# Hybrid encoder block on 8 cores: FF1 split by features instead of by tokens, all transposes on TensorE, one step order from the first block on

## The chip, the cores and the metric

One Trainium2 chip, 8 cores. Each core computes one sequence of the batch of 8 (8192 positions of 1024 channels) with the same program and no traffic between cores. The metric is the device time in microseconds of the slowest core; lower is better. All waits between engines are semaphores written by hand, and each engine runs its own list of instructions in order.

## The reference

One layer, post-norm. Per sequence (s = 8192, d = 1024):

```
proj = x @ w_in                                # 1792 columns: q 512 | k 128 | v 128 | u 512 | v_g 512
attn = softmax(q k^T / 8 - slope*|t-s|, |t-s| <= 128, with a sink logit) v    # 8 query heads, 2 key heads
sgu  = gelu(u) * (W_s @ LN(gelu(v_g)) + b)     # per 128 positions, 8 channel groups
mix  = concat(RMSNorm(attn), RMSNorm(sgu)) @ w_out
x1   = LN1(alpha*x + mix)
out  = LN2(alpha*x1 + relu(x1 @ w_ff1)^2 @ w_ff2)       # w_ff1: 1024x4096, w_ff2: 4096x1024
```

Scores are banded: a block of 128 queries sees its own, the previous and the next block of 128 keys.

## The kernel before

There are three stages.

*Mixing, with a part of FF1 beside it.* A block is 128 positions (64 blocks), one step `t` takes block `t` through the projections and finishes older blocks behind it. The parts on TensorE are `q_part` (four parts of the queries), `kv`, `gu` and `gv` (the two gate projections), `scores(m, j)` for the three key blocks j, `values(m, h)` for the two groups of heads, `spatial` (the gate's mixing over positions) and `mix(m, hf)` (the product with w_out in two halves). VectorE adds the bias to the scores (`biased`, one call for each half of the heads, so six a block), normalizes the gate (`gate_norm`), forms the gate (`gate_gain`, `gate_bias`, `gate`), scales attention and gate (`attn_scale`, `gate_scale`), adds the residual (`mix_add`) and does LN1 (`ln1_stats`, `ln1_mean`, `ln1_centre`, `ln1_scale`). ScalarE takes exponentials, gelus (with a table load before and after), copies and squares. GpSimd computes each reciprocal root as an add and a power of one column (`rsqrt`: `gate_root`, `gate_rms`, `attn_rms`, `ln1_root`), and issues the loads of transposed x, the writing of x1 as bf16 (`x1_half`) and the loads of W1 (`w1_load`). SyncE issues the other DMAs.

A unit `unit(u)` is one FF1 tile: 128 features by 512 tokens, 8 matmuls of 128x512. After it come a relu on ScalarE into `rl`, a square on VectorE (even units, `half`) or ScalarE (odd ones, `square`), and a store of two units to `hsc` in HBM. The first `TE` = 7 steps have an order of their own and no units; from step 7 on units lie between the parts by a table (`SLOTS`), four or five a step, and seven in each of the last three steps. They cover the first half of the tokens and all 4096 features: NU = 256 units.

Transposes: for the first `NPE` = 8 blocks the normalized attention and gate are transposed by TensorE (`mix_transpose`, 8 of 128x128), and by DMA (`mix_turn`) for the rest. x1 goes to HBM as bf16 (`x1h`) and comes back through a transposing DMA, into `x1T` for units (`x1_turn`) or into `xS` for the second stage (`set_load`).

*FF1, second stage.* The second half of the tokens is done by a seven-product scheme. The problem of 1024 tokens by 1024 inputs by 256 features is cut in 2x2x2; seven block products, each of 4 matmuls of 128x512 (`quarter`), take the place of eight. One such round `i` is 28 matmuls; there are NG = 4 groups of tokens by 16 parts p, so NQ = 64 rounds. Sums of weights (`a_sum`, four operations on VectorE, in the first group's rounds) and of tokens (`b_sum`, four operations a group) are needed, and after the products five additions (`add`). The results leave as `hq` to `hsc`, three buffers deep. Beside it the sums of W2 are made: `w2_load`, five GpSimd operations, `w2_store` into `w2x` in HBM, one of 32 pieces a round from round `W2AT` = 14 on.

*FF2* by the same scheme: 32 rounds of 7 products of 16 matmuls (`product`), LN2 and the stores. Its weights replace those of FF1 in SBUF (`w1q`, `ext`) in the last 16 rounds of the second stage, partly cast from the original `w_ff2` (W11 and W22), partly from `w2x`.

The banks of PSUM: 0 transposes and the spatial product, 1 and 2 the projections and mix, 3 and 4 the scores, 5 the values, 6 and 7 the units.

Of the kernel before, what the change touches and what calls it, by code (L numbers as in the profile page):

```python
# [13 lines left out]
D = 1024  # L14
# [11 lines left out]
TE = 7  # L26
NPE = 8
LATE = 7
W2AT = 14
W1AT = {0: (0, 1), 1: (2, 3), 2: (4, 5), 3: (6, 7)}  # L30
SLOTS = {0: (), 1: (1,), 2: (1, 5), 3: (1, 3, 6), 4: (1, 3, 5, 7), 5: (2, 3, 4, 5, 7), 6: (0, 1, 2, 4, 6, 7),
         7: (1, 2, 3, 4, 5, 6, 7), 8: (0, 1, 2, 3, 4, 5, 6, 7)}
# [28 lines left out]
def build_nc(T=SEQ):  # L61
# [3 lines left out]
    STEPS = NB + 3  # L65
    NG = max(3, NJ // 4)
    G0 = NJ // 2 - NG
    NU = 64 * G0
    NQ = NG * 16

# [28 lines left out]
    x1h = nc.dram_tensor("x1h", [T, D], BF16).ap()  # L99
    hsc = nc.dram_tensor("hsc", [NI, 128, 8192], BF16).ap()  # L100
    w2x = nc.dram_tensor("w2x", [8, 128, 5, 2, 512], BF16).ap()
# [20 lines left out]
    MIX0 = M.off  # L122
    w_in_q = M.tile("w_in_q", BF16, [8, 512])
# [3 lines left out]
    IN1 = M.off  # L127
    xT = M.tiles("xT", BF16, [8, 128], 3)
    wsT = M.tile("wsT", BF16, [8, 128])
    biasT = M.tile("biasT", BF16, [3, 1024])  # L130
    LG = M.tile("LG", F32, [512])
    LB = M.tile("LB", F32, [512])
    qz = M.tiles("qz", BF16, [512], 2)
    kT = M.tiles("kT", BF16, [128], 5)
    vaug = M.tile("vaug", BF16, [6, 2, 66])
    gu_sb = M.tile("gu_sb", F32, [512])
    gv_sb = M.tile("gv_sb", F32, [512])
    vn = M.tiles("vn", BF16, [512], 2)
# [1618 lines left out]
```

## Time and profile before

| | before |
|---|---|
| time of the slowest core, median of 3 runs | 2551.22 us (2548.73 to 2563.75) |
| profiled execution, span of the slowest core | 2554.3 us (cores: 2530.8 to 2554.3) |
| TensorE busy | 2416.9 us, 95% |
| VectorE busy | 1843.0 us, 72% |
| ScalarE busy | 1159.8 us, 45% |
| GpSimd busy | 906.8 us, 35% |
| DMA | 401.98 MB, mean 157 GB/s |

In the rows, PE is TensorE, DVE VectorE, ACT ScalarE, POOL GpSimd, SP SyncE. L539 is line 539 of the program. A timeline row gives start, length, engine, line, operation, output<-inputs, tile sizes and how many instructions were merged (x8); in brackets stands the idle time just before it and what ended it. Matmuls overlap, so the time that a group takes is read from the start of one row to the start of the next.

### The profile page before, as it was taken

The page shows a single profiled execution, that of the slowest core. Times are in us where ns is not written, and L with a number is a line of the kernel's source. Part 1 is how long each engine was busy: PE and PEld are TensorE (multiplying, and loading weights), DVE is VectorE, ACT ScalarE, POOL GpSimd, SP SyncE. Part 2 cuts the span into 40 slices and gives each one's busy share as a digit, 9 for nine tenths or more (in the row PEclk, how much of TensorE's full clock was granted, in tenths as well). Part 3 has the DMA queues.
Part 4 walks back from the last instruction along what each step waited for, and adds up shares of the span by engine and source line. Part 5 has one row for each costly group of instructions (what it writes and reads, how often), then busy time and mean ns, then how long its engine had stood idle before and what let it go on. Part 6 is the DMA issues. An engine that isn't in the chain of part 4 may idle for free.

```text
span 2554.3 us, 49571 instructions; the slowest of 8 cores (2530.8 to 2554.3 us)
## 1 busy us (share of the span) xinstructions
PE 2416.9 (95%) x15020; PEld 1187.8 (47%) x15020; DVE 1843.0 (72%) x3151; ACT 1159.8 (45%) x2067; POOL 906.8 (35%) x1139
## 2 busy tenths in 40 slices
PE   3679999999999999999999999988999999999998
PEld 2445555555555555555544434333444444444443
DVE  3667788888888888888878766655666666666656
ACT  3546666666666666666656656654101001001000
POOL 1422222222222222222210255521555555555554
PEclk7789999999999999999999999999999999999999
DMA  9975575654556466565454599998445445455452
GB/s 258 134 143 118 124 146 117 143 127 121 136 132 138 119 127 144 121 143 127 117 143 110 131 235 224 228 242 231 168 167 185 168 175 182 162 185 181 154 193 99
DMA packets 314916, 401.98 MB, mean 157 GB/s; under 512 B 141408, under 2 KB 247904, under 8 KB 305568
## 3 DMA queue, kind: packets, MB, share of 16 engines
q1 hardware_dynamic: 267808, 248.32, 35.5%
q0 software_dynamic: 30032, 56.64, 14.0%
q10 hardware_dynamic: 16816, 93.85, 11.2%
q8 instruction: 127, 2.08, 0.4%
q14 instruction: 133, 1.09, 0.2%
HBM read 235.42 MB, written 161.48 MB: 155 GB/s over the span
## 4 chain that ended last, share of the span: by engine, by line
PE 80%; DMA 5%; DVE 4%; issue 4%; SPq 3%; POOL 2%; ACT 1%; DVEq 0%; POOLq 0%; ACTq 0%
PE psum L668 30%; PE psum L556 15%; PE psum L539 9%; PE psum L621 7%; PE psum L422 4%; PE psum L464 4%; PE psum L452 4%; DMA w2st<-w_ff 3%; PE psum L477 2%; PE psum L487 2%; POOL w2o L1463 1%; DMA hsc<-hq 1%; SPq L1581 1%; PE psum L437 1%; PE psum L439 1%
## 5 line engine op out<-in xcount | busy, mean ns | idle before, releaser
L556 PE MATMUL psum<-x1T,w1q 128*128 128x512 bf16 x2048 | 482.7, 380 | 0.0
L1382 POOL TENSOR_SCALAR stats<-stats 128x1 f32<-128x1 f32 x320 | 102.2, 319 | 1045.1 <-ACT sgu_n L798 365.6
L668 PE MATMUL psum<-w1q,hT 128*128 128x512 bf16 x1984 | 445.6, 380 | 3.3 <-DMA w1q<-w_ff 3.3
L920 ACT ACTIVATE x1r<-x1r,stats 128x1024 f32<-128x1024 f32 x62 | 77.0, 1243 | 682.5 <-DVE stats L1323 667.9
L750 ACT ACTIVATE pT<-sS 128x512 bf16<-128x512 f32 x380 | 235.8, 622 | 240.6 <-DVE sS L950 240.3
L668 PE MATMUL psum<-ext,hT 128*128 128x512 bf16 x1536 | 342.0, 379 | 0.0
L1308 DVE SCALAR_TENSOR_TENSOR x1r<-psum,x1r 128x512 f32<-128x512 f32 x320 | 208.6, 685 | 152.1 <-PE psum L668 150.5
L668 PEld LDWEIGHTS psum<-w1q,hT 128*128 128x128 bf16 x1984 | 194.5, 98 | 238.8 <-issue 5.9
L950 DVE SCALAR_TENSOR_TENSOR sS<-psum,biasT 128x512 f32<-128x512 f32 x380 | 253.8, 683 | 70.4 <-PE psum L477 36.5
L621 PE MATMUL psum<-xS,w1q 128*128 128x512 bf16 x1024 | 260.5, 383 | 32.0 <-DVE u L1262 18.8
L556 PEld LDWEIGHTS psum<-x1T,w1q 128*128 128x128 bf16 x2048 | 185.0, 98 | 214.5 <-issue 27.9
L1384 POOL TENSOR_TENSOR stats<-stats 128x1 f32<-128x1 f32 x320 | 255.5, 798 | 48.6 <-POOL stats L1382 1.3
L539 PE MATMUL psum<-w_out_bf,mixT 128*128 128x512 bf16 x1024 | 238.5, 387 | 0.0
L668 PEld LDWEIGHTS psum<-ext,hT 128*128 128x128 bf16 x1536 | 150.3, 98 | 181.2
L1495 POOL TENSOR_TENSOR x1r<-x1r,G 128x1024 f32<-128x1024 f32 x62 | 170.2, 2744 | 112.9 <-ACT x1r L920 112.9
L733 ACT ACTIVATE rl<-psum 128x512 f32<-128x512 f32 x256 | 150.8, 589 | 115.6 <-PE psum L556 110.1
L621 PE MATMUL psum<-xS,ext 128*128 128x512 bf16 x768 | 198.7, 381 | 0.0
L1463 POOL TENSOR_TENSOR w2o<-w2st 128x256 bf16<-128x256 f32 x160 | 116.0, 758 | 203.6 <-DMA w2st<-w_ff 203.5
L621 PEld LDWEIGHTS psum<-xS,w1q 128*128 128x128 bf16 x1024 | 97.7, 98 | 164.1 <-issue 54.8
L723 ACT ACT_TABLE_LOAD x129 | 165.5, 1283 | 3.6 <-DVE vaug L981 1.3
L422 PE MATMUL psum<-xT,w_in_q 128*128 128x128 bf16 x2048 | 139.4, 224 | 14.7 <-ACT w_in_q L756 14.7
L539 PEld LDWEIGHTS psum<-w_out_bf,mixT 128*128 128x128 bf16 x1024 | 97.4, 99 | 113.8 <-issue 11.9
(123 smaller groups left out, 3387.3 us busy)
## 6 DMA issues: line engine op xcount, KB each, us to landing
hT<-hsc ACTq DMA_DIRECT2D x60, 1024.0 KB, 7.6
ybuf<-x SPq DMA_DIRECT2D x64, 512.0 KB, 5.3
x1s<-ybuf SPq DMA_DIRECT2D x64, 512.0 KB, 2.9
hsc<-hst SPq DMA_DIRECT2D x128, 256.0 KB, 2.9
hsc<-hq SPq DMA_DIRECT2D x64, 512.0 KB, 7.4
out<-x1r SPq DMA_DIRECT2D x31, 1024.0 KB, 4.0
x1r<-x1s ACTq DMA_DIRECT2D x29, 1024.0 KB, 6.2
xT<-xt POOLq DMA_DIRECT2D x64, 256.0 KB, 5.8
```

Of the source, the lines that this page charges most:

```text
L422: ins = e.matmul(psQ(b)[:, ic * 128:(ic + 1) * 128], lhsT=w_in_q[:, c, ic * 128:(ic + 1) * 128], rhs=xT[b % 3][:, c, :], start=(c == 0), s ...
L539: ins = e.matmul(ps, lhsT=mixT[m % 2][:, c, :], rhs=w_out_bf[:, c, hf * 512:(hf + 1) * 512], start=(c == 0), stop=(c == 7))
L556: ins = e.matmul(psH[u % 2], lhsT=w1q[fc // 4][:, c, (fc % 4) * 128:(fc % 4 + 1) * 128], rhs=x1T[j % 2][:, c, :], start=(c == 0), stop=(c ...
L621: ins = e.matmul(bank(4 * (i % 2) + z), lhsT=lhs[:, c, :], rhs=rhs[:, c, :], start=(c == 0 and not onto), stop=(c == 3), skip_group_check= ...
L668: ins = e.matmul(ps, lhsT=lhs[:, kc, :], rhs=w2s(kc, w), start=(kc == 0 and not onto), stop=(kc == 15), skip_group_check=onto)
L723: e.activation(out=wscr[:, 1:2], in_=wscr[:, 0:1], func=func).then_inc(warm_a, 1)
L733: e.activation(out=rl[u % 2], in_=psH[u % 2], func=AF.Relu).then_inc(relu_a, 1)
L750: e.activation(out=p_slot(m, j, h), in_=sS[h], func=AF.Exp).then_inc(exp_a, 1)
L950: e.scalar_tensor_tensor(out=sS[h], in0=psS[h], scalar=0.125, in1=biasT[:, j, h * 512:(h + 1) * 512], op0=ALU.mult, op1=ALU.add).then_inc( ...
L1308: e.scalar_tensor_tensor(out=place[c], in0=bank((5 * i + k) % 8), scalar=sign / ALPHA, in1=place[c], op0=ALU.mult, op1=ALU.add).then_inc(y ...
L1384: e.tensor_tensor(out=dst, in0=dst, in1=mhalf, op=ALU.pow).then_inc(done, 1)
L1495: e.tensor_tensor(out=y, in0=y, in1=G2, op=ALU.mult).then_inc(g2_p, 1)
```

## The change

- FF1 is split by features. All tokens take the first 8 of 32 feature tiles as units (NU = 128, exactly two a step, from step 7 to step 70), and the other 24 as rounds of the seven-product scheme: NG = 8 groups of 1024 tokens by NP = 12 parts, NQ = 96 rounds.
- All transposes are TensorE's: `mix_transpose` for every block, and `x1_transpose` for x1, which comes by an SBUF to SBUF casting DMA (`x1b`). ScalarE copies both out of PSUM (`mix_copy`, `x1_copy`). x1 goes to HBM already transposed (`x1t`), and `set_load` is a plain load.
- One order of the step from t = 0 on; the last steps (STEPS = NB + 10) hold the units that are left, the token sums of the first group and two weight sums.
- `biased` and `expo` are one instruction for all heads. Several tiles (`gu_sb`, `gv_sb`, `sgu_f`, `attn_f`, `pT`) have two buffers. The squares are divided the same way, but the even unit's is ScalarE's and the odd one's VectorE's. The copy of the queries is ScalarE's throughout.
- The gate's bias and product (`gate_bias`, `gate`) are in the vector function; they are there before the change too.
- W11 and W22 are cast from `w_ff2` to `w2x` by GpSimd's DMAs in steps 12 to 26 (`w2_cast`); the sums of W2 are made one piece every two rounds, rounds 2 to 64. Only half of W1 is loaded at the start, the rest (`w1_load(4)` to `(7)`) after the last projection, as its place is now that of `w_in`.
- Token sums and the first FF2 sums are cut in halves, one half a round.

```diff
+NP = 12
+P0 = 4
+W1AT = {3: (0,), 4: (1,), 5: (2,), 6: (3,)}
-    NG = max(3, NJ // 4)
-    NU = 64 * G0
-    NQ = NG * 16
+    NG = T // 1024
+    STEPS = NB + 10
+    NU = 8 * NJ
+    NQ = NG * NP
...
+    def unit_at(b, k):
+        u = 2 * (b - 3) + k
+        return u if 0 <= u < NU else None
...
+        def x1_transpose(r):
+            e.wait_ge(x1b_in[r % 2], 16 * (r // 2 + 1))
+            if r + 1 < NB:
+                e.wait_ge(mixcp_a, r + 2)
...
+            for c in range(8):
+                ins = e.transpose(psT[:, c, :], x1b[r % 2][:, c * 128:(c + 1) * 128], ident)
+            ins.then_inc(tx_mm, 1)
...
+        # TensorE
+        for t in range(STEPS):
+            queries(t)
             kv(t)
+            spatial(t - 1)
+            unit(unit_at(t - 4, 0))
+            scores(t, 0)
+            mix_transpose(t - 2)
+            unit(unit_at(t - 4, 1))
+            scores(t - 1, 2)
+            mix(t - 2, 0)
+            mix(t - 2, 1)
             gu(t)
+            values(t - 1, 0)
             gv(t)
             scores(t, 1)
+            x1_transpose(t - 3)
+            values(t - 1, 1)
...
+        # ScalarE
+        for t in range(STEPS):
+            keys(t); queries(t); expo(t - 1, 1); mix_copy(t - 2); expo(t, 0); vals(t)
+            relu(unit_at(t - 4, 0)); square(unit_at(t - 4, 0)); relu(unit_at(t - 4, 1))
+            gate_squares(t - 1); expo(t - 1, 2); gelus(t); x1_copy(t - 3); attn_squares(t - 1)
...
+        # VectorE
+        for t in range(STEPS):
+            attn_rec(t - 2, 1); attn_out(t - 2, 1); gate_norm(t - 1); biased(t - 1, 1)
+            gate_gain(t - 1); attn_scale(t - 2); gate_bias(t - 1); biased(t, 0)
+            ln1_scale(t - 3); gate(t - 1); biased(t - 1, 2); mix_add(t - 2, 0)
+            half(unit_at(t - 4, 1)); mix_add(t - 2, 1); ln1_stats(t - 2); ln1_mean(t - 2)
+            attn_den(t - 1, 0); ln1_centre(t - 2); attn_rec(t - 1, 0); attn_out(t - 1, 0)
+            gate_stats(t); gate_mean(t); attn_den(t - 1, 1); gate_scale(t - 1)
+            if NB + 3 <= t < NB + 7:
+                b_sum(0, 2 * (t - NB - 3))
+                b_sum(0, 2 * (t - NB - 3) + 1)
+            if t in (NB + 6, NB + 7):
+                a_sum(P0 + t - NB - 6)
...
+        # GpSimd
+        for t in range(NB + 3):
+            x_load(t + 2 if t >= 1 else NB)
+            gate_rms(t - 1); ln1_root(t - 2); gate_root(t); attn_rms(t - 1); x1_half(t - 2)
+            for q in W1AT.get(t, ()):
                 w1_load(q)
+            if 12 <= t < 28 and t % 2 == 0:
+                w2_cast((t - 12) // 2)
+            if t == NB + 1:
+                w1_load(4)
+        for q in range(5, 8):
+            w1_load(q)
...
+        # SyncE
+        for t in range(STEPS):
+            store(unit_at(t - 5, 1))
+            y_load(t if t >= 4 else NB)
+            x1_store(t - 3)
+            if t >= 8 and (t - 8) % 4 == 0 and (t - 8) // 4 < NJ:
+                x1t_store((t - 8) // 4)
...
+            if t == NB + 3:
...
+                set_load(0, 2)
+                set_load(0, 3)
```

(Calls that the source has one to a line are joined here by semicolons.)

## Rows read from the trace of the kernel before

**Rows 1.** Seven stretches: length, each engine's busy time, granted clock, DMA share, GB/s.

```profile
0.00:174.43 174.43, 102.47 (x798) 60.27 (x799) 97.42 (x190) 80.88 (x140) 50.54 (x98) 0.76 0.90 187
174.43:1291.50 1117.07, 1096.68 (x8629) 583.12 (x8627) 926.77 (x1714) 718.35 (x1380) 294.71 (x570) 1.00 0.57 129
1291.50:1338.00 46.50, 44.41 (x219) 20.15 (x219) 31.65 (x51) 21.13 (x37) 8.20 (x12) 1.00 0.60 150
1338.00:1440.00 102.00, 97.72 (x443) 42.28 (x444) 86.54 (x157) 62.69 (x108) 0.00 (x0) 1.00 0.40 100
1440.00:1640.00 200.00, 186.50 (x849) 81.16 (x848) 129.03 (x188) 123.12 (x212) 107.50 (x150) 1.00 1.01 226
1640.00:1766.20 126.20, 113.53 (x503) 49.89 (x502) 78.80 (x115) 74.15 (x126) 30.91 (x52) 0.93 0.84 219
1766.20:2554.30 788.10, 775.58 (x3585) 350.95 (x3583) 492.80 (x740) 79.46 (x66) 414.91 (x258) 0.99 0.50 172
```

**Rows 2.** TensorE's timeline, one steady step.

```profile
788.06 0.61 PE L422 MATMUL psum<-xT,w_in_q 128*128 128x128 bf16 x8
...
790.38 1.89 PE L556 MATMUL psum<-x1T,w1q 128*128 128x512 bf16 x8
792.11 0.61 PE L437 MATMUL psum<-xT,w_in_kv 128*128 128x128 bf16 x8
...
793.00 1.89 PE L452 MATMUL psum<-w_in_gu,xT 128*128 128x512 bf16 x8
794.73 1.89 PE L464 MATMUL psum<-w_in_gv,xT 128*128 128x512 bf16 x8
...
803.58 0.53 PE L487 MATMUL psum<-vaug,pT 128*128 128x65 bf16 x12
803.95 3.62 PE L539 MATMUL psum<-w_out_bf,mixT 128*128 128x512 bf16 x16
807.40 0.61 PE L422 MATMUL psum<-xT,w_in_q 128*128 128x128 bf16 x8
```

**Rows 3.** TensorE's timeline, transposes of an early block and what follows.

```profile
201.72 0.39 PE L512 MATMUL psum<-ident,attn_n 128*128 128x128 bf16 x4
...
202.17 1.89 PE L556 MATMUL psum<-x1T,w1q 128*128 128x512 bf16 x8
```

**Rows 4.** TensorE's timeline, first query products of steps 3, 6 and 7.

```profile
92.00 1.95 PE L422 MATMUL psum<-xT,w_in_q 128*128 128x128 bf16 x32
...
153.95 1.95 PE L422 MATMUL psum<-xT,w_in_q 128*128 128x128 bf16 x32
...
174.43 1.95 PE L422 MATMUL psum<-xT,w_in_q 128*128 128x128 bf16 x32
```

**Rows 5.** Groups by line, 92 to 600 us: busy us, mean ns, idle.

```profile
L942 DVE TENSOR_TENSOR hst<-rl 128x512 bf16<-128x512 f32 x46 | 31.6, 688 | 2.2 <-ACT rl L733 2.1
...
L790 ACT ACTIVATE mixT<-psum 128x1024 bf16<-128x1024 bf16 x7 | 7.1, 1011 | 0.0
```

**Rows 6.** GpSimd's timeline, roots of LN1 and of the gate.

```profile
794.53 1.32 POOL L1384 TENSOR_TENSOR stats<-stats 128x1 f32<-128x1 f32 x1
...
799.56 0.22 POOL L1382 TENSOR_SCALAR stats<-stats 128x1 f32<-128x1 f32 x1 [0.58 <-DVE stats L1046]
799.92 0.57 POOL L1384 TENSOR_TENSOR stats<-stats 128x1 f32<-128x1 f32 x1
```

**Rows 7.** DMA issues: count, KB each, median us from issue to landing.

```profile
x1h<-ybuf POOLq DMA_DIRECT2D x64, 256.0 KB, 4.6
```

**Rows 8.** TensorE's timeline, starts of rounds in the FF1 stage.

```profile
1360.25 2.08 PE L621 MATMUL psum<-xS,w1q 128*128 128x512 bf16 x8
...
1366.48 2.08 PE L621 MATMUL psum<-xS,w1q 128*128 128x512 bf16 x8
...
1418.70 1.02 PE L621 MATMUL psum<-xS,w1q 128*128 128x512 bf16 x4 [1.17 <-DVE u L1262]
...
1426.07 1.02 PE L621 MATMUL psum<-xS,w1q 128*128 128x512 bf16 x4 [1.17 <-DVE u L1262]
```

More of the change, by code:

```diff
@@ L443, in gu @@
         def gu(b):
+            if not live(b):
+                return
             if b == 0:
@@ L455, in gv @@
         def gv(b):
+            if not live(b):
+                return
             if b == 0:
@@ L1018, in vector, with ln1_stats @@
         e.wait_ge(lb_d, 8)
-        def ln1_stats(m, hf):
-            e.wait_ge(madd_d, 2 * m + hf + 1)
-            e.bn_stats(out=st12[m % 2][:, hf * 6:hf * 6 + 6], in_=ybuf[m % 3][:, hf * 512:(hf + 1) * 512]).then_inc(bn1_d, 1)
+        def ln1_stats(m):
+            if not live(m):
+                return
+            for hf in range(2):
+                e.wait_ge(madd_d, 2 * m + hf + 1)
+                e.bn_stats(out=st12[m % 2][:, hf * 6:hf * 6 + 6], in_=ybuf[m % 4][:, hf * 512:(hf + 1) * 512]).then_inc(bn1_d, 1)
         def ln1_mean(m):
+            if not live(m):
+                return
             e.wait_ge(bn1_d, 2 * m + 2)
@@ new lines, in b_sum @@
+                    e.wait_ge(tr_mm, NB)
+                elif g >= 2:
+                    e.wait_ge(p_mm, 7 * NP * (g - 1))
+            if k == 1:
+                e.wait_ge(bs_d, 8 * g + half + 1)
+            elif k == 3:
+                e.wait_ge(bs_d, 8 * g + half + 3)
+            o, a, b = ((t1, b12, b11), (t2, b22, t1), (b12, b22, b12), (t4, b21, t2))[k]
+            h = slice(2 * half, 2 * half + 2)
+            e.tensor_tensor(out=o[:, h, :], in0=a[:, h, :], in1=b[:, h, :], op=ALU.subtract).then_inc(bs_d, 1)
@@ L1254, in h_sums, with h_first @@
                 e.tensor_tensor(out=o, in0=a, in1=b, op=op).then_inc(hs_d, 1)
+        def h_first(n):
+            k, half = divmod(n, 2)
+            h = slice(8 * half, 8 * half + 8)
+            lo, hi = hT[0]
+            a11, a21, a12, a22 = lo[:, h, 0:128], lo[:, h, 128:256], hi[:, h, 0:128], hi[:, h, 128:256]
+            s5, s1, s2 = hS[0]
+            if n == 0:
+                for z in range(2):
+                    e.wait_ge(hT_in[z], hT_need(0))
+                e.wait_ge(p_mm, 7 * (NQ - NP))
+            o, a, b, op = ((s5[:, h, :], a11, a12, ALU.add), (s1[:, h, :], a11, a22, ALU.add), (a12, a12, a22, ALU.subtract),
+                           (s2[:, h, :], a21, a22, ALU.add), (a21, a21, a11, ALU.subtract))[k]
+            ins = e.tensor_tensor(out=o, in0=a, in1=b, op=op)
+            if half:
+                ins.then_inc(hs_d, 1)
         for i in range(NQ):
-            g, p = divmod(i, 16)
+            g, k = divmod(i, NP)
             b = 4 * (i % 2)
@@ L1395, in w1_load, with w2_cast @@
                             ).then_inc(w1_in[q], 16)
+        def w2_cast(k):
+            w = W11 if k < 4 else W22
+            src = w_ff2[k].rearrange("p (q c h n) -> p q c h n", q=2, c=2, h=2)[:, :, :, k // 4, :]
+            for q in range(2):
+                e.dma_start(out=w2x[2 * (k % 4) + q, :, w], in_=src[:, q]).then_inc(w2c_out, 16)
         e.iota(tmpA[:, 0:128], [[1, 128]], base=0, channel_multiplier=-1,
```

1084 lines of the change are left out of this document (451 added, 633 removed).

## Prediction, written before the changed kernel was built or run

> **What bounds the kernel now.** I read the stretches first. The kernel is a mixing stage with a slice of FF1 beside it, an FF1 stage by seven products, and an FF2 stage. TensorE is busy 1096.68 of 1117.07 us in the steady mixing steps, 775.58 of 788.10 in FF2, but only 102.47 of the first 174.43 and 397.75 of the 428.2 of the FF1 stage [rows 1]. So the end is set by TensorE's amount of work, plus two leaks: the start, where its clock is granted at 0.76 (a mix of the 1.2 and 2.4 GHz levels), and the FF1 stage's 200 us in which the DMA share is 1.01 while W2 is combined [rows 1]. The steady step comes next: one step is 19.34 us from the first query product to the next [rows 2]. VectorE works 926.77/57 = 16.3 us of a step [rows 1], ScalarE 12.6. Hence a change that takes TensorE work out of a step gains until VectorE, or a loop of waits, ends last.
>
> **Prices.** A unit (8 matmuls of 512 columns) takes 792.11 - 790.38 = 1.73 us, so 0.216 a matmul. kv takes 0.89, gu 1.73, the four heads' values 0.37, mix 3.45 [rows 2]. The 32 query matmuls take about 1.8 (2.32 up to the unit, less a pair of scores, about 0.5). Eight transposes take 202.17 - 201.72 = 0.45 us, 56 ns from one start to the next [rows 3].
>
> **Work on TensorE.** Before, half of the tokens take 256 plain units (2048 matmuls) and the other half 64 rounds of 28 (1792). After, all tokens take 8 of 32 feature tiles plainly (128 units, 1024 matmuls) and the rest in 8 x 12 = 96 rounds (2688). That is 128 matmuls fewer, -27.7 us. Against it stand 16 transposes a block for all 64 blocks, where there were 8 for the first 8 blocks: +960 x 56 ns = +54 us. By TensorE's work alone the change loses 26 us; any gain must come out of idle time.
>
> Four transposes span 0.39 us at starts 56 ns apart, so one lasts 0.39 - 3 x 0.056 = 0.22, and successive ones overlap [rows 3]. The Trainium skill (VectorE: DVE Perf Modes, The three transpose paths) gives 390 ns for a 128x128 transpose on TensorE against 1309 ns in the DMA crossbar. Taken one after the other, 960 would add 374 us by the page; this is a rival below, and the row speaks against it.
>
> **Stage by stage, against the profiled 2554.3 us.**
>
> *Start, seven steps, 174.43 us.* Steps 3 to 5 take (153.95 - 92.00)/3 = 20.65 us each, the next 20.48 [rows 4]; yet their TensorE work is about 12: 1.8 + 0.89 + 1.73 x 2 + scores about 1 + 0.45 + 0.74 + 0.25 + 3.45. The old order puts scores, exponentials, values and gate in a row behind the projections. The new one uses a block's scores a step later and lets gate and values of block t-1 run beside queries and kv of block t. I walked the new order with the prices above: TensorE still waits for the queries' copy (0.9), for the scaled attention (0.8) and for the first biased scores (1.3), and while it idles the clock may fall, as it does now (1.5). 12 + 0.45 + 4.5 is about 17; I take 16.5 for steps 3 to 6. Step 0 can overlap the projections of block 1 with its own gate, and step 1 loses its serial tail, while the cast of w_out stays: step 3 starts at about 81 instead of 92. Together 81 + 66 = 147, a gain of 27; bounds 15 and 35. W1 loads are halved here, so the DMA share of 0.90 falls.
>
> *Steady steps.* 57 of them from 174.43 to 1291.5, with 235 units. Less the 7 extra units that is (1117.07 - 12.1)/57 = 19.38 for four units. Two units go (-3.46) and two groups of eight transposes come (+0.90): 16.82 if every present wait stays. The lower end has none of them: 1.8 + 0.89 + 0.23 + 2 x 1.73 + 3 x 0.42 + 0.90 + 3.45 + 2 x 1.73 + 0.74 = 16.2. VectorE: one square fewer (0.6 of its 0.688 [rows 5] before the next starts) and one query copy fewer (0.6), moved to ScalarE; three pairs of bias additions become one each, whose bodies stay. 16.3 - 1.2 = 15.1 us. ScalarE: two relus and one square fewer (-1.6), the query copy +0.5, and two copies of transposes at 1.011 each [rows 5] (+1.9 net of overlap): 12.6 + 0.8 = 13.4. So TensorE remains the longest, by 1.1 us over VectorE.
>
> The question is the waits. Three loops, walked with these durations from the start of queries(t):
> - gate. gv ends at 15.04, ScalarE's gelu 0.8, statistics 0.7 + 0.3, the root on GpSimd 0.24 + 0.36 + 0.57 [rows 6], the normalization 0.65, with 0.2 of handovers: 18.9 - 16.2 = 2.7 in the next step, and spatial(t-1) stands at 2.68. No slack.
> - attention. Values end at 16.2; sum, reciprocal and product until 1.9 of the next step, squares until 2.9, root until 4.3, scale until 4.9, and the transposes stand at 5.1.
> - x1. ln1_scale ends at 7.8, the DMA to x1b is issued 0.6 later and lands after 4.6 [rows 7]: 13.0, and its transposes stand at 15.4. 2.4 us of cover; without it every later landing is paid in full.
> With two loops at zero slack I take 16.45, between 16.2 and 16.8: 57 x 16.45 = 938 us, a gain of 179.
>
> The row shows that a root is 0.57 us alone, but 1.32 when VectorE centres a row with two SBUF inputs [rows 6]; the root of the gate now falls beside the scaling of the gate, which has one. The Trainium skill (GPSIMD Engine Reference, Specifications) says that GpSimd's SBUF interface is shared with VectorE and contends with instructions of two SBUF inputs or in a 2-port mode; the trace agrees for two inputs. What it would cost here is the second rival.
>
> *Tail, 46.5 us.* Work: two mixes, 14 units (6 of blocks under way, 8 of the last group) 24.2, three groups of x1 transposes, two of mix: about 34.5. Waits: the last two x1b copies cannot be covered. mix(63), then add, statistics, root, centre, scale (about 4.8) and DMA 0.6 + 4.6, with only 3.5 us of units and one transpose beside it; walked, it leaves about 11 us idle, plus 1.3 for the last copy. The differences of the first token group (eight halves of 0.6) run in the last units, whose set_load is issued only there and shares the queues with 8 MB of W1: 4 us late. With the clock's fall 3 more: 55, a loss of 8.5; bounds 0 and 20.
>
> *FF1 stage, 428.2 us.* A round is 28 x 0.216 = 6.05 us when TensorE sets it. With the four weight sums in it VectorE sets it at 1366.48 - 1360.25 = 6.23; with a token difference of 1.22 more, at 7.37 [rows 8]. After: 96 x 6.05 = 581. Rounds 0 to 9 have weight sums (+0.2 each), six of them also a half difference (+0.6 each): +6. Then the DMA. The dense 200 us move 226 GB/s at a share of 1.01 and cost TensorE 13.5; the last 126.2 cost 12.7 [rows 1]. The W2 work is spread from 32 rounds over 64, the DMA transposes of the tokens become plain loads, and W11 and W22 are cast earlier, in the mixing stage. Bytes of rounds 0 to 64: h 34 MB, W2 in and out 27, tokens 10, W1 8, about 79 MB in 395 us, 200 GB/s. I take 7 us for what remains: 594, a loss of 166; bounds 587 and 620.
>
> *FF2 stage, 788.1 us.* Same products; the last eighth of the weights can be loaded only after round 95. It waits now and will wait then: 788, plus or minus 4.
>
> *Edits at nothing.* "Gate bias and product on VectorE" already stand there in the vector function and stay. x1 goes to HBM transposed, 1 MB per four steps, and the W2 casts are 8 pieces in steps 12 to 26, beside a DMA share of 0.57 [rows 1]; if that cover were gone, each would delay an x1b landing, with 2.4 us free each. On SyncE a store of h now queues behind the wait for ln1_scale and before the load of the next x; that x is needed two steps later. On GpSimd x1_half waits in front of the next gate_rms; its input comes 3 us later.
>
> **Sum.** 2554.3 - 27 - 179 + 8.5 + 166 = 2523; the walk forward (147 + 938 + 55 + 594 + 788) gives 2522. The median of the runs lies 3.1 us under the profiled execution's span: 2519 us, -1.3%.
>
> **The rivals.**
> - *DMA still fills the FF1 stage* (0.12). If the first 65 rounds lose the 6.7% that TensorE loses in the dense window, 395 x 0.067 = 26 us instead of 7: 2538. For: 200 GB/s is near 226. Against: half the rate of W2 work, no transposes.
> - *A loop of waits sets the step* (0.18), the case on the other side. Place: gate root on GpSimd to spatial(t-1), no slack. If VectorE's neighbour holds the root as the centring does, +0.75: 17.2 us, 57 x 0.75 = +43, 2562; if the attention's root is held as well, up to +1.5 and 2604. It decides from 16.45 + 32/57 = 17.0 us a step on: above this the kernel is slower than before.
> - *The start is bound by its weights, not by its order* (0.06): no gain of 27, 2546.
> - *The waits vanish* (0.07): 16.2 a step, 35 at the start: 2497.
> - *Transposes don't overlap* (0.02): at the 220 ns that one lasts, 960 x (220 - 56) = +157: 2679.
> - *The forecast* (0.55), 2500 to 2540, of which 0.40 lie more than 1% below.
>
> A measurement of this kernel tells about 1% from no change. Faster by over 1% (under 2526): 0.40 + 0.07 + 0.02 = 0.49. Within 1%: 0.15 + 0.12 + 0.06 + half of the loops, 0.37. Slower: 0.14. The range 2495 to 2572 takes in the forecast, DMA, start, vanishing waits and the milder loop.
>
> **What would show it.** Step starts of the queries 16.2 to 16.8 us apart at a granted clock of 1.00; spatial idle for vn below 0.3 us; step 7 near 147, the FF1 stage from about 1140 to 1734 with rounds of 6.05; DMA share under 0.9 in it; x1 transposes without a wait before block 62. It is wrong if the steps are 17 us or more (idle in front of spatial or of the mix transposes), if rounds wait for hsc stores, or if the early steps still take 20 us.

## The result, and the profile after

The changed kernel takes 2581.18 us (median of 4 runs, 2577.24 to 2583.21) where the kernel before, run beside it, takes 2549.97 (2548.66 to 2563.75): 1.2% more by these medians. In some executions the cores of one die run at a lower granted clock and take longer, so the ratios below compare only executions without this; here the ratio is 1.0103, 95% interval 1.0075 to 1.0132. The changed kernel is about 1% slower; the prediction said 1.3% faster, 2495 to 2572 us. The profiled execution has a span of 2581.4 us on core 3, against 2554.3 before.

These are the stretches of the changed kernel that answer to [rows 1]: start until step 7, the 57 steps 7 to 63, the tail, the FF1 stage, the FF2 stage. Columns as there: length, busy time of PE, PEld, DVE, ACT, POOL, granted clock, DMA share, GB/s.

```profile
0.00:149.60 149.60, 94.30 (x822) 53.73 (x823) 93.26 (x168) 79.51 (x120) 39.41 (x76) 0.85 0.72 173
149.60:1098.90 949.30, 936.69 (x8556) 530.94 (x8552) 830.57 (x1426) 732.39 (x1198) 341.65 (x588) 1.00 0.55 134
1098.90:1168.77 69.87, 46.88 (x214) 20.55 (x211) 30.89 (x56) 22.89 (x36) 17.16 (x31) 0.72 0.63 141
1168.77:1792.70 623.93, 603.63 (x2688) 266.89 (x2689) 440.47 (x681) 393.39 (x668) 137.82 (x174) 0.96 0.61 177
1792.70:2581.40 788.70, 773.91 (x3585) 350.52 (x3583) 491.68 (x742) 79.33 (x67) 412.44 (x254) 0.99 0.46 172
```

| stretch | before | forecast | after | off by |
|---|---|---|---|---|
| start to step 7 | 174.4 | 147 | 149.6 | +2.6 |
| 57 steps | 1117.1 | 938 | 949.3 | +11.3 |
| tail | 46.5 | 55 | 69.9 | +14.9 |
| FF1 stage | 428.2 | 594 | 623.9 | +29.9 |
| FF2 stage | 788.1 | 788 | 788.7 | +0.7 |

Start and steps give 25 + 168 us and tail and FF1 stage take 23 + 196: 27 us lost where 32 were to be won. Half of the 59 us between lies in the FF1 stage. (Core 3 is the slowest core and has a low granted clock in the first rounds of that stage; the mean of all cores is 619.4 us there, 25 above the forecast.) The view below says what TensorE waited for in that stage: engine, line and tile, released by; us in total, times, longest.

```profile
PE psum L585 <- DVE xS L1094: 14.6, 7, 2.4
PE psum L585 <- DVE u L1179: 5.7, 4, 2.0
PE psum L585 <- DVE ext L1069: 4.8, 1, 4.8
```

L1094 is b_sum, the differences of a token group. Seven waits, and there are seven changes of group. One of them in the timelines of TensorE and VectorE (start, us, line, operation, idle time before):

```profile
1339.34 1.03 PE L585 MATMUL psum<-xS,ext 128*128 128x512 bf16 x4
1342.42 1.02 PE L585 MATMUL psum<-xS,w1q 128*128 128x512 bf16 x4 [2.05 <-DVE xS L1094]
```

```profile
1340.89 0.68 DVE L1179 SCALAR_TENSOR_TENSOR u2t<-psum,u2t 128x512 f32<-128x512 f32 x1
1341.49 0.68 DVE L1094 TENSOR_TENSOR xS<-xS,xS 128x1024 bf16<-128x1024 bf16 x1
1344.55 0.69 DVE L1179 SCALAR_TENSOR_TENSOR u2t<-psum,y1t 128x512 f32<-128x512 f32 x1 [2.38 <-PE psum L585]
```

The first row of VectorE is the last addition of round 11, the second the last half difference. The source makes the eight half differences in rounds 4 to 11, each at the end of its round in VectorE's queue. The last one therefore starts only when VectorE has taken up the last product of round 11 (the add at 1340.89), and TensorE, done with it since about 1340.4, stands until 1342.42.

The step is 16.65 us in the mean, not 16.45. The median step is 16.54; of the 45 that start between 300 and 1060 us, eight take over 16.9. TensorE's timeline has these rows for one of the 16.54 (717.21 to 733.75), the answer to [rows 2]:

```profile
716.31 0.62 PE L528 MATMUL psum<-ident,x1b 128*128 128x128 bf16 x8
716.85 0.52 PE L482 MATMUL psum<-vaug,pT 128*128 128x65 bf16 x12
717.21 1.95 PE L416 MATMUL psum<-xT,w_in_q 128*128 128x128 bf16 x32
...
719.44 0.61 PE L430 MATMUL psum<-w_in_kv,xT 128*128 128x128 bf16 x8
720.17 0.39 PE L499 MATMUL psum<-vn,wsT 128*128 128x64 bf16 x8
...
733.75 1.45 PE L416 MATMUL psum<-xT,w_in_q 128*128 128x128 bf16 x23
```

Eight matmuls of kv at 56 ns are 0.45 us, but the spatial product starts 0.73 after them: 0.28 us of idle, which the view of waits mostly leaves out as too short. Between x1's transposes and the values another 0.09 goes (0.54 for 0.45). VectorE's timeline up to the same spatial product:

```profile
712.42 0.69 DVE L902 SCALAR_TENSOR_TENSOR ybuf<-psum,ybuf 128x512 f32<-128x512 f32 x1 [0.44 <-PE psum L546]
713.02 1.28 DVE L976 BATCH_NORM_STATS2 stats<-ybuf 128x6 f32<-128x512 f32 x2
...
714.73 1.28 DVE L991 SCALAR_TENSOR_TENSOR ybuf<-ybuf,stats,G 128x1024 f32<-128x1024 f32 x1
...
716.27 0.42 DVE L927 TENSOR_TENSOR attn_f<-psum,stats 128x256 f32<-128x256 f32 x1 [0.17 <-DVE stats L918]
716.90 0.70 DVE L1006 BATCH_NORM_STATS2 stats<-gv_sb 128x6 f32<-128x512 f32 x1 [0.21 <-ACT gv_sb L754]
...
719.37 0.55 DVE L1020 TENSOR_SCALAR vn<-gv_sb,stats 128x512 bf16<-128x512 f32 x1 [0.35 <-POOL stats L1303]
```

The spatial product waits by the source for two things, vn and ScalarE's copy of x1 out of the same bank of PSUM. That copy ends at 719.23, 0.94 before the product, and vn at 719.92, 0.25 before it; so it is vn that holds it:

```profile
718.23 1.00 ACT L775 ACTIVATE x1T<-psum 128x1024 bf16<-128x1024 bf16 x1
```

Two chains lie in the step, and both are worked through in the experiments: the mix, its second add (L902), LN1's statistics and centring (L976, L991), the attention half (L927), the values at 716.85; and the gate's statistics (L1006), the root on GpSimd, vn (L1020, ends at 719.92), the spatial product at 720.17.

The tail, in TensorE's timeline:

```profile
1143.25 1.01 PE L528 MATMUL psum<-ident,x1b 128*128 128x128 bf16 x8 [8.92 <-DMA x1b<-ybuf]
1145.63 18.33 PE L560 MATMUL psum<-x1T,w1q 128*128 128x512 bf16 x64 [1.37 <-ACT x1T L775]
1168.77 1.87 PE L585 MATMUL psum<-xS,w1q 128*128 128x512 bf16 x4 [4.81 <-DVE ext L1069]
```

The last bf16 copy of x1 is waited for 8.92 us; the 64 matmuls behind it take 18.33, 0.286 each instead of 0.216, at a granted clock of 0.75, a mix of 1.2 and 2.4 GHz.

### The profile page after: what moved, and what is told of

The parts are those of the page before. It is cut to its first block, busy times and chain, and to the rows that moved or that the text cites. A ratio compares the mean times of both kernels' runs of the same rounds, so it can differ in the third digit from the quotient of the medians.

```text
span 2581.4 us, 51569 instructions; the slowest of 8 cores (2562.1 to 2581.4 us)
## 1 busy us (share of the span) xinstructions
PE 2455.4 (95%) x15852; PEld 1222.6 (47%) x15852; DVE 1886.9 (73%) x3069; ACT 1307.5 (51%) x2086; POOL 948.5 (37%) x1123
## 3 DMA queue, kind: packets, MB, share of 16 engines
q0 software_dynamic: 29840, 61.09, 14.9%
## 4 chain that ended last, share of the span: by engine, by line
PE 89%; DVE 3%; issue 3%; DMA 2%; ACT 1%; SPq 1%; POOL 1%; DVEq 0%; POOLq 0%; ACTq 0%
PE psum L633 29%; PE psum L585 22%; PE psum L546 9%; PE psum L560 8%; PE psum L444 4%; PE psum L457 4%; PE psum L416 4%; PE psum L469 2%; PE psum L482 2%; PE psum L516 1%; PE psum L528 1%; DMA wsf<-ws_s 1%; PE psum L430 1%; PE psum L428 1%; DMA x1b<-ybuf 1%
## 5 line engine op out<-in xcount | busy, mean ns | idle before, releaser
L585 PE MATMUL psum<-xS,w1q 128*128 128x512 bf16 x1536 | 392.1, 389 | 25.1 <-DVE xS L1094 14.6
L1301 POOL TENSOR_SCALAR stats<-stats 128x1 f32<-128x1 f32 x320 | 178.6, 558 | 636.0 <-DVE stats L1236 233.6
L585 PE MATMUL psum<-xS,ext 128*128 128x512 bf16 x1152 | 305.4, 389 | 0.0
L585 PEld LDWEIGHTS psum<-xS,w1q 128*128 128x128 bf16 x1536 | 151.9, 100 | 219.1 <-issue 65.0
L560 PE MATMUL psum<-x1T,w1q 128*128 128x512 bf16 x1024 | 250.5, 390 | 2.3 <-ACT x1T L775 1.4
L893 DVE SCALAR_TENSOR_TENSOR sS<-psum,biasT 128x1024 f32<-128x1024 f32 x190 | 231.7, 1219 | 15.7 <-PE psum L469 15.7
L1303 POOL TENSOR_TENSOR stats<-stats 128x1 f32<-128x1 f32 x320 | 210.6, 658 | 48.3 <-POOL stats L1301 1.3
L709 ACT ACTIVATE pT<-sS 128x1024 bf16<-128x1024 f32 x190 | 199.5, 1050 | 26.8 <-DVE sS L893 26.6
L585 PEld LDWEIGHTS psum<-xS,ext 128*128 128x128 bf16 x1152 | 114.9, 100 | 143.1 <-issue 26.5
L1435 POOL TENSOR_TENSOR x1r<-x1r,B 128x1024 f32<-128x1024 f32 x62 | 145.6, 2349 | 8.9
```

The source lines that it names most:

```text
L560: ins = e.matmul(psH[u % 2], lhsT=w1q[fc // 4][:, c, (fc % 4) * 128:(fc % 4 + 1) * 128], rhs=x1T[j % 2][:, c, :], start=(c == 0), stop=(c ...
L585: ins = e.matmul(bank(4 * (i % 2) + z), lhsT=lhs[:, c, :], rhs=rhs[:, c, :], start=(c == 0 and not onto), stop=(c == 3), skip_group_check= ...
L709: e.activation(out=pT[m % 2][:, j, :], in_=sS[slot(m, j)], func=AF.Exp).then_inc(exp_a, 1)
L893: e.scalar_tensor_tensor(out=sS[slot(m, j)], in0=psS2, scalar=0.125, in1=biasT[:, j, :], op0=ALU.mult, op1=ALU.add).then_inc(sb_d, 1)
L1301: e.tensor_scalar(out=dst, in0=src, scalar1=eps, scalar2=None, op0=ALU.add).then_inc(added, 1)
L1303: e.tensor_tensor(out=dst, in0=dst, in1=mhalf, op=ALU.pow).then_inc(done, 1)
```

## The experiments

Twelve more kernels ran. The table has what the trace of one execution of each gives, as means over the cores: when step 7's first query product starts, the step (from step 7 to step 63, over 56), from step 63's first product to the first of the FF1 stage ("tail" here, so one step is in it), the FF1 stage and the ratio to the kernel before, with its interval. FF2 is 787 to 788 in all that ran on the first chip.

| run | step 7 | step | tail | FF1 | ratio |
|---|---|---|---|---|---|
| changed kernel | 150.6 | 16.64 | 83.0 | 619.4 | 1.0103 [1.0075, 1.0132] |
| double | 149.9 | 17.16 | 85.5 | 615.9 | 1.0211 [1.0190, 1.0232] |
| early | 151.8 | 16.64 | 82.2 | 597.9 | 1.0007 [0.9989, 1.0024] |
| warm | 150.4 | 16.64 | 80.4 | 618.7 | 1.0099 [1.0084, 1.0114] |
| cast | 151.2 | 16.64 | 84.2 | 614.7 | 1.0096 [1.0081, 1.0111] |
| early_order | 147.2 | 16.30 | 81.8 | 594.5 | 0.9921 [0.9904, 0.9937] |
| eod | 143.4 | 15.92 | 95.6 | 591.5 | 0.9858 [0.9840, 0.9876] |
| elc2 | 150.5 | 16.63 | 75.6 | 590.3 | 0.9960 [0.9945, 0.9975] |
| eodl | 144.6 | 15.91 | 86.2 | 590.9 | 0.9824 [0.9808, 0.9840] |
| dmax * | 151.1 | 16.70 | 98.2 | | 1.0245 [1.0222, 1.0268] |
| early_load * | 151.0 | 16.63 | 88.4 | | |
| elc * | 151.4 | 16.66 | 84.0 | | |
| eld * | 151.1 | 16.71 | 93.2 | | |

\* These four ran on another chip, where the kernel before itself took 2586 us and cores 4 to 7 were granted a lower clock; only the mean of cores 0 to 3 stands here, their FF1 stage is left out, and the times of three of them are not compared. The changed kernel did not run there. Where their tails are set beside its tail below, that is across chips; its own mean over cores 0 to 3 is a step of 16.63 and a tail of 83.9.

### early: the token differences one round sooner

```
-if p < 4 and g + 1 < NG:
+if p < 2 and g + 1 < NG:
...
-    set_load(g + 1, p)
+    set_load(g + 1, 2 * p)
+    set_load(g + 1, 2 * p + 1)
...
-if k >= 4 and g + 1 < NG:
-    b_sum(g + 1, k - 4)
+if 3 <= k < 11 and g + 1 < NG:
+    b_sum(g + 1, k - 3)
```

Expected:

> The loads of the next group's tokens go out two per round in rounds 0 and 1 (one per round in rounds 0 to 3 before) and the sums of its second operand are made one round earlier, in rounds 3 to 10; the work is the same. Theory, seven waits of 2.05 us at the group starts of the FF1 stage are there only because the last of these sums is made in the last round: they vanish, the stage falls from 624 to about 610, the median from 2581 to about 2567. Rival, VectorE or ScalarE is as late at the group's start for another reason (the adds of the products are then late instead): the wait changes its name and the median stays within 4 us of 2581.

Measured: 2556.57 us, 24.6 less than the changed kernel, and the FF1 stage 21.5 us shorter. What TensorE still waits for in the stage:

```profile
PE psum L585 <- DVE u L1179: 9.1, 9, 2.0
PE psum L585 <- DVE ext L1069: 5.4, 1, 5.4
PE psum L585 <- ACT y1t L826: 2.4, 1, 2.4
```

The row of b_sum is gone and nothing took its place at the changes of group: the last seven groups of twelve rounds take 72.5 us each on almost every core, a round of 6.04. (All rows of the view above lie in the first group.) In the changed kernel six of these seven, those that end in a change of group, mostly take 74.7 to 77 (the wait of 2, and at some changes about 1.7 more, where the adds piled up behind it), and the eighth group, which no change ends, takes 72.5. These groups give 17.0 of the 21.5 us. The first group, which holds the seventh change, gives 4.5, of which some may be the low clock that cores 2 and 3 had there. So one late half difference is about 20 us, more than the seven rows show; without it the change is level with the kernel before (ratio 1.0007), not faster. The theory's 14 was too little because it counted only these rows. The loads were moved with the differences, which need them; no run separates the two.

### double, dmax, early_order, eod: what holds the step

In double every transpose is issued twice. In dmax the eight of x1 go back to the DMA.

```
                 src = ...
+                e.transpose(psT[:, c, :], src, ident)
                 ins = e.transpose(psT[:, c, :], src, ident)
```

```
-            x1_transpose(t - 3)                      # TensorE, and x1_copy on ScalarE
...
+            e.dma_start_transpose(out=x1T[j % 2][:, :, s * 128:(s + 1) * 128],
+                                  in_=x1h[m * 128:(m + 1) * 128, :])
```

Expected of double:

> Every transpose of the steps is issued twice (16 more of 56 ns per step, 0.90 us); nothing else changes. Theory, TensorE sets the step of the changed kernel (its idle time in the 949 us of steps 7 to 63 is only 8 us): the step grows from 16.65 to 17.5, all 64 steps by 55 to 60 us, the median to about 2638 (2630 to 2645). Rival, the waits between the engines set the step and the transposes fill TensorE's gaps: the step grows by under 0.3, the median stays under 2600.

Expected of dmax:

> The transposes of x1 alone go back to the DMA engines (through a bf16 copy in DRAM, as in the kernel before); the other transposes, the step order and the split FF1 stay as changed. Theory, TensorE's work sets the step: 8 transposes of 56 ns leave it, 0.45 us, of which the run with doubled transposes lets 63% to 100% show, so the step falls from 16.65 to 16.2 to 16.4, the 57 steady steps by 16 to 26 us; the tail loses up to 5 of it to the DMA's longer way; median 2558 to 2570. Rival, the waits between engines set the step, or the DMA's way to x1 transposed delays the units of FF1: the step stays at 16.6 or more and the median at 2578 or above.

Measured: double's median is 2609.07 us and its step 17.16, 0.52 more for 0.90 us of transposes. That is neither number of the two theories. dmax's step is 16.70 on cores 0 to 3, no shorter at all, where early_load, whose steps are those of the changed kernel, has 16.63 on the same chip: the rival holds for the step. The tail is 98.2, 14 us above the changed kernel's 83.9, and not 5; on one chip, from early_order to eod, the same edit makes it 14 longer too (81.8 to 95.6). (The ratio, 1.0245, is from the other chip.) The waits of TensorE in dmax's steps 7 to 63, and its timeline in one of them:

```profile
PE psum L485 <- DVE attn_f L927: 27.1, 56, 0.8
PE psum L562 <- DMA x1T<-x1h: 5.2, 1, 5.2
```

```profile
704.97 0.52 PE L485 MATMUL psum<-vaug,pT 128*128 128x65 bf16 x12 [0.47 <-DVE attn_f L927]
...
707.56 0.61 PE L433 MATMUL psum<-w_in_kv,xT 128*128 128x128 bf16 x8
708.29 0.39 PE L500 MATMUL psum<-vn,wsT 128*128 128x64 bf16 x8
```

56 waits of 0.48 us, one a step, stand exactly where the 0.45 us of transposes stood. They are in front of the values' second half, which overwrites what VectorE's attn_out of the first half reads. In the changed kernel's timeline above, this first ring runs from the mix's last product (the add at 712.42 waited for it) to the end of L927 at 716.69, 4.3 us in VectorE's queue, with 1.28 of it for a centring that nobody waits for; the values stand at 716.85. The same queue then feeds the second ring, to vn; its gap stands in dmax as before (0.73 from kv to the spatial product), although there the product does not wait for a copy of x1. The usual step of dmax is 16.54 again. So the step is held by rings; the transposes of x1 fill time that TensorE would spend waiting. double first fills the 0.36 us of gaps and then lengthens the step: in its steps the spatial product starts 0.45 after kv, and the usual step is 17.07, which is 16.54 + 0.90 - 0.36 within 0.01. TensorE's own work is then 17.07 - 0.90 = 16.17.

early_order shortens both rings at once, on top of early; no run shortens one of them alone:

```
-            gu(t); values(t - 1, 0); gv(t)            # TensorE
+            gv(t); values(t - 1, 0); gu(t)            # with PSUM banks, gelus exchanged
...
-            attn_den(t - 1, 0); ln1_centre(t - 2); attn_rec(t - 1, 0); attn_out(t - 1, 0)
-            gate_stats(t); gate_mean(t)
+            attn_den(t - 1, 0); attn_rec(t - 1, 0); gate_stats(t); attn_out(t - 1, 0)
+            gate_mean(t); ln1_centre(t - 2)
```

> The run early with another order in the steps: the gate's product gv ahead of gu on TensorE and ScalarE, and on VectorE the first attention half and the gate's statistics ahead of the centring of the first norm. In the run dmax the 0.45 us of transposes taken off TensorE came back as 56 waits of 0.5 us for VectorE's first attention half, and the step stayed at 16.7. Theory, the steady step of the changed kernel is held by two rings, TensorE's products of mix to VectorE's norm and attention half, and gv to the gate's root to the spatial product; TensorE's own work is only 16.3: with both rings shorter the step falls from 16.65 to 16.3 to 16.4, the stage from 949 to about 932, and the ratio to the kernel before by 0.006 to 0.007 against early (1.0007). Rival, VectorE's queue as a whole or ScalarE's holds the step: it stays at 16.6 or more.

eod has, besides, the transposes of dmax:

> early_order with the transposes of x1 on the DMA engines as in the run dmax. Theory of the two rings: what the transposes cost TensorE now shows, the step is 15.85 to 15.95 and the steady stage 905 to 910 (27 us under early_order's). Rival, VectorE's queue (14.6 us busy of 16.65) or DMA latency holds it: 16.3 or more.

Measured: 16.30 and 15.92 in the mean, and the ratio falls by 0.0086 and by 0.0063 more. Both steps are as the theory of the two rings has them (2531.43 and 2516.56 us); the first ratio fell more than the 0.006 to 0.007 expected, as the start, 4.6 us shorter, and the FF1 stage, 3.4, gave something too. The usual step is 16.18 and 15.73: early_order's is 0.36 below the changed kernel's, the two gaps, and only now do the eight transposes of x1 show, with 0.45 us. TensorE's timeline in early_order, where kv and the spatial product are 0.45 apart:

```profile
708.32 0.61 PE L430 MATMUL psum<-w_in_kv,xT 128*128 128x128 bf16 x8
708.77 0.40 PE L499 MATMUL psum<-vn,wsT 128*128 128x64 bf16 x8
```

A few longer steps make the rest of the means, in these two and in the changed kernel. In some of them the transposes wait for x1b (four waits, 4.1 us together, on early_order's profiled core).

### cast, early_load, elc, elc2: the tail

cast lets ScalarE make the last two bf16 copies of x1:

```
+            e.wait_ge(y2_d, m + 1)
+            e.activation(out=x1b[m % 2], in_=ybuf[m % 4], func=AF.Copy).then_inc(x1c_a, 1)
```

> The bf16 copy of x1 that the last two blocks' transposes read is made by ScalarE instead of by a DMA; nothing else changes. Theory, the wait of 8.92 us for that DMA ahead of the last transposes is on the path, and a copy of about 1 us takes its place: the tail falls from 70 to about 65, the median by 4 to 8 us to about 2575. Rival, the last block's second norm ends as late and ScalarE's queue holds the copy behind other work: the wait stays at 7 us or more and the median within 3 us of 2581.

Measured: the last transposes come 6 us sooner (they start within 53.4 us of step 63's first product, in the mean, for 59.7), the FF1 stage does not: the tail is 84.2, the median 2579.49 us, and the expected 8.92 us wait is down to 3.53. TensorE's timeline, then VectorE's:

```profile
1137.06 1.01 PE L532 MATMUL psum<-ident,x1b 128*128 128x128 bf16 x8 [3.53 <-ACT x1b L774]
1139.44 14.20 PE L564 MATMUL psum<-x1T,w1q 128*128 128x512 bf16 x55 [1.37 <-ACT x1T L786]
1161.71 3.57 PE L564 MATMUL psum<-x1T,w1q 128*128 128x512 bf16 x8 [8.06 <-ACT rl L696]
1170.10 1.87 PE L589 MATMUL psum<-xS,w1q 128*128 128x512 bf16 x4 [4.82 <-DVE ext L1081]
```

```profile
1158.98 1.30 DVE L1106 TENSOR_TENSOR xS<-xS,xS 128x1024 bf16<-128x1024 bf16 x2 [12.36 <-DMA xS<-x1t]
1160.19 0.68 DVE L897 TENSOR_TENSOR hst<-rl 128x512 bf16<-128x512 f32 x1
```

The wait for x1 became a wait of 8.06 in front of the last unit. The chain, by the source and the rows: the unit waits for ScalarE's relu, that for VectorE's square (L897), and this stands in VectorE's queue behind the first differences, which wait 12.36 us for the tokens' load. The load shares the DMA engines with the last four quarters of W1. Neither theory had this place.

So the next three move the W1 quarters. early_load adds to early:

```
-            if t == NB + 1: w1_load(4)
-        for q in range(5, 8): w1_load(q)
+            if t == NB: w1_load(4); w1_load(5)
+            if t == NB + 1: w1_load(6)
+        w1_load(7)
```

> The run early (2557) with one more edit: quarters 4 to 6 of FF1's weights are loaded one or two steps earlier in the tail, when the DMA engines are at a share of 0.1 to 0.4, and only quarter 7 after the last block. Theory, the DMA burst at the end of the steps (share 1.04 from 1145 us on in the run cast) holds back the tokens' load, with it VectorE's queue, the units of FF1 and the first sums: the time from step 63's first product to the FF1 stage's first product (83 us in the mean of the cores) falls by 5 to 8, the median to about 2550. Rival, the wait of 8.9 us for the last bf16 copy of x1 sets the tail: it stays at 83 and the median within 3 us of 2557.

elc is early_load with cast's copies:

> The run early_load with the last two bf16 copies of x1 made by ScalarE as in the run cast. Theory, in cast the 6 us won at the last transposes were lost again in the DMA burst behind them; with the burst spread they stay: tail about 77 to 72 us or less, median about 2545. Rival, something else is late by as much (the second operand's sums or the last quarter of the weights): the tail is that of early_load, the median within 3 us of it.

elc2 moves quarters 4 and 5 to t == NB - 1 and quarter 6 to t == NB:

> As elc, but quarters 4 and 5 of FF1's weights are loaded a whole step earlier (in GpSimd's queue they stood behind a wait until 1119 us in elc), quarter 6 one step earlier. Theory, the tail's end is set by the DMA burst (share 1.0 from 1130 to 1160 us in elc, VectorE waits 11.8 us for the tokens' load and the last units stand behind it): the time from step 63's first product to the FF1 stage's first falls from 84 to 74 to 78. Rival, the last quarter alone, which must wait for the last block, is as late: it stays above 81.

Measured on cores 0 to 3: early_load's tail is 88.4, neither the 75 to 78 of the theory nor the 83 of the rival. Beside the 83.9 of the changed kernel on the first chip the last transposes start 5 us later, and what they wait for is the copy of x1, which now has weights ahead of it on GpSimd's queue; that this order is the reason is not shown. elc's tail is 84.0: ScalarE's copies take 4.4 off early_load's on the same chip, but the 72 to 77 of the theory is missed, and it is no shorter than the changed kernel's. GpSimd's timeline in elc shows that the loads hardly moved:

```profile
1119.65 4.48 POOL L1334 DMA_DIRECT2D w1q<-w_ff  x8
```

The two quarters of step 64 were issued at 1119.65, behind attn_rms's wait for the attention's squares. In elc2 they go out at 1104.45, the tail is 75.6, inside the theory's 74 to 78 and 6.6 less than early's on the same chip, the first group of FF1 rounds takes 82.6 instead of 90.0, and the ratio is 0.9960 (2542.28 us). The copies alone gave the tail nothing (cast, 84.2); the loads alone took 9.4 off the tail where x1 is transposed by DMA (eod to eodl). Now the 63 recorded matmuls behind the last transposes run without the wait of 8:

```profile
1132.95 1.01 PE L532 MATMUL psum<-ident,x1b 128*128 128x128 bf16 x8 [3.54 <-ACT x1b L774]
1135.33 16.06 PE L564 MATMUL psum<-x1T,w1q 128*128 128x512 bf16 x63 [1.37 <-ACT x1T L786]
1156.21 1.46 PE L589 MATMUL psum<-xS,w1q 128*128 128x512 bf16 x4 [4.82 <-DVE ext L1081]
```

### warm: the clock of the tail

Some 90 matmuls that nobody reads fill the tail:

```
+        def filler(ps, n):
+            for k in range(n):
+                e.matmul(ps, lhsT=ident, rhs=w1q[0][:, k % 8, :], start=True, stop=True)
```

> Some 90 matmuls with outputs that nobody reads fill TensorE's idle time at the end of the steps (12 at step 64, 18 and 42 around the last transposes, 20 ahead of the FF1 stage); nothing else changes. Theory, the granted clock of 0.81 that cores 2 and 3 show from 1126 to 1264 us follows from the idle time in the tail of the steps: with the gap filled these cores go at 1.00 like the others, the first 95 us of their FF1 stage lose about 15 us, and the slowest core ends at 2562 to 2570. Rival, the clock of these cores is lower in the tail for a reason that filling does not touch: the granted clock is still 0.81 there, and the median stays within 4 us of 2581 or rises by the 5 to 10 us of the filling.

The stretch 1170 to 1264 on core 3, of the changed kernel, of warm, and of early, which has no filling:

```profile
1170.00:1264.00 94.00, 89.58 (x334) 36.00 (x332) 69.32 (x119) 47.07 (x80) 25.16 (x30) 0.80 0.63 151
```

```profile
1170.00:1264.00 94.00, 81.00 (x345) 34.03 (x346) 75.81 (x125) 53.41 (x91) 29.44 (x35) 0.93 0.47 146
```

```profile
1170.00:1264.00 94.00, 83.08 (x358) 35.05 (x357) 72.72 (x125) 50.58 (x86) 25.08 (x32) 0.94 0.57 158
```

The granted clock is 0.93 there instead of 0.80, but that is not shown to be the filling's doing, as early has 0.94 and cast 0.95 without it. What the filling does raise is the clock of the tail itself: from 1130 to 1170 core 3 has 0.98 in warm, 0.70 in the changed kernel and 0.75 in early. In the 94 us only 11 more matmuls are done than in the changed kernel, and the median is 2580.41: the rival's time, though not its clock of 0.81. Where the clock is higher, TensorE waits for VectorE instead, which in these rounds makes the weight sums (8 waits for its adds, 10.1 us, on core 0 of warm; TensorE's busy time on core 3 falls from 89.58 to 81.00). The low clock of cores 2 and 3 comes and goes: of the four executions of the changed kernel, two have a mean clock of 0.972 to 0.974 on these cores and take 2582.91 and 2583.21 us, two have 0.979 to 0.983 and take 2579.45 and 2577.24. By these four it is worth about 5 us of the time.

### eld and eodl: together

eld is early_load with dmax, eodl is eod with the loads of elc2.

> early_load and dmax together. If the three savings are of different places, they add: 2581 minus 25 (early) minus 6 (load) minus 11 to 23 (dmax) is 2527 to 2540, below the kernel before. Rival, the transposing DMAs of the last blocks stand in the burst of loads and the tail grows by what the steps win: 2545 or above.

> eod with the earlier loads of elc2 (not its copies by ScalarE: there is no bf16 copy of x1 on chip in this one). If the savings add, the median is below the kernel before by 1% or more: 2581 minus 25 (early), 19 and 26 (order and transposes), plus 3 to 5 for the longer tail, minus 5 for the loads is 2508 to 2516, a ratio of 0.983 to 0.986. Rival, the tail grows by what the loads save, since the transposing DMAs of the last blocks queue behind them: ratio 0.99 or above.

eld's tail is 93.2 on cores 0 to 3, 5 less than dmax's and 4.8 more than early_load's on the same chip, and its step is 16.71: the transposing DMAs win nothing in the steps and lose in the tail. eodl's median is 2507.8 us, ratio 0.9824, just below the expected range: the savings add, and this version beats both kernels. Its tail is still 86.2, 10.6 above elc2's, with one long wait in it:

```profile
PE psum L562 <- DMA x1T<-x1h: 18.2, 1, 18.2
```

Transposing by DMA in the steps and on TensorE for the last group would be the next thing; it wasn't tried.

## Why the prediction was wrong, point by point

- *FF1 stage, 594 said, 623.9 measured: the step that failed.* "Rounds 0 to 9 have weight sums, six of them also a half difference: +6" took the differences as VectorE's work in a round, which costs nothing in groups 1 to 7 (VectorE is busy 440.47 of 623.93 us). It did not ask when the last of them is due. The source makes it in round 11 and TensorE needs it in round 0 of the next group. By the means over the cores (619.4 measured) early shows that this is about 20 of the 25 us. The rest is the start of the stage: 17.9 us above 96 rounds in early, 10 in elc2, where 13 (6 + 7) was said. Core 3 is 4.6 above the mean, 2 of it in the first group (96.5 us for 94.4), where its granted clock was 0.80. The round itself was right: 6.05 said, 6.04 measured. The DMA rival fell; the share is 0.61 and no row of TensorE's waits names a DMA.
- *Steps, 16.45 said, 16.65 measured: right in kind, a term too small.* The lower end was TensorE's work alone, 16.2, and it is 16.18. The gate's loop was named with no slack, and it binds: 0.28 us for vn. The loop from the mix through VectorE's centring to the first attention half was not among the three that were walked, and it binds too, 0.08. The rest, 0.1 in the mean, is in a few long steps. "Two groups of eight transposes come (+0.90)" counted x1's in full; dmax shows that in this order they stand on time that would be idle, and eod that they cost 0.45 once it is not.
- *The rival of the loops, 17.2 a step.* It rested on the gate's root being held by VectorE's neighbour as the centring holds one, +0.75 us. It isn't: its add takes 0.37 us, 0.15 more than in [rows 6]. GpSimd's timeline has LN1's root first and then the gate's:

```profile
714.83 1.26 POOL L1301 TENSOR_SCALAR stats<-stats 128x1 f32<-128x1 f32 x1 [2.06 <-DVE stats L982]
...
718.11 0.37 POOL L1301 TENSOR_SCALAR stats<-stats 128x1 f32<-128x1 f32 x1 [1.30 <-DVE stats L1012]
718.63 0.57 POOL L1303 TENSOR_TENSOR stats<-stats 128x1 f32<-128x1 f32 x1
```

  The long one stands beside L991 (714.73 to 716.01), which reads two tensors of SBUF. The Trainium skill (GPSIMD Engine Reference, Specifications) has contention at the shared SBUF interface for such instructions; the trace agrees, but what it delays is LN1's root (its add takes 1.26 us), and that has slack: it is done at 716.81, and ln1_scale reads it at 723.94.
- *Tail, 55 said, 69.9 measured.* Two terms were too small. Some 16 us of waits were foreseen (11 + 1.3 + 4); the rows add up to 23 (3.08 + 1.27 + 2.66 + 0.88 + 8.92 + 1.37 + 4.81). And the work, priced at 34.5 with 3 more for the clock, kept TensorE busy for 46.9 us at a granted clock of 0.72, so the low clock took about 12 and not 3. Left out among the waits were the first weight sums, 4.8 to 5.6 in front of round 0 in every run but warm (1.4). The DMA burst of W1 and tokens, put at 4, is more: elc2, with W1 loaded sooner and ScalarE's copies, gets 7 us back in the tail and 7 in the first rounds. What a full clock would give back is not the 12: warm has 0.98 at the end of the tail, and its tail, with the filling in it, is 80.4 for 83.0, as other waits then set the end.
- *Start, 147 said, 149.6 measured; FF2, 788 said, 788.7 measured.* Both within 3 us. The rivals of these stretches fell, and so did that of transposes one after the other: eight still start within 0.45 us.
- *"By TensorE's work alone the change loses 26 us; any gain must come out of idle time"* stands. The change did win idle time in the start and the steps. It made new idle time at seven group starts and in the tail, and there the forecast had too little.
- *The chances.* By the prediction's own list "within 1%" is 0.15 + 0.12 + 0.06 + 0.09 = 0.42 and not 0.37, which leaves 0.09 for slower and not 0.14. What came, about 1% slower for the group starts and the tail, was none of its rivals.

## What to carry to other kernels

For each product that a helper engine makes ahead, ask when the last piece is due and what stands before it in its queue, not only whether the engine has time for all: 0.7 us of work, a round late, cost about 20 over seven groups. A saving on an engine whose work is within about 2% of a ring of waits shows only when the ring is shortened too; doubling and removing the same instructions (+0.52 us for 0.90, none for 0.45) tells how far the two are apart. A wait in a tail may hide another of the same length, so look at what is late next before taking it away. A clock that differs between two runs is not yet the work of the edit: look at the same window in runs without it.

## What the hardware showed that was not expected

On the second chip, the FF1 stage without idle time did not get the full clock, and the kernel before took 2586 us there for 2550 on the first. The window 1260 to 1780 of early_load on core 0, then on core 4:

```profile
1260.00:1780.00 520.00, 517.26 (x2277) 231.54 (x2322) 367.02 (x554) 341.83 (x581) 113.28 (x144) 0.96 0.59 183
```

```profile
1260.00:1780.00 520.00, 519.96 (x2184) 224.79 (x2183) 348.33 (x520) 321.14 (x546) 102.04 (x135) 0.90 0.55 168
```

TensorE is busy throughout and granted 0.96 and 0.90; twelve rounds take mostly 75.2 us on cores 0 to 3 and about 80.5 on cores 4 to 7, for 72.5 on the first chip. A version that takes idle time out of TensorE may thus win less on one chip than on another; all ratios below 1 here are from the first chip.
